# Projection weights split in half chunks, blocks run half by half with the second group's values last, and a ring of eleven weight slots

### What does this kernel compute?

```
h    = rms_norm(x, ab_norm_g)
proj = h @ w_in                       # 1024 x 5632, eleven blocks of 512 columns:
                                      # u, gv (gate values), then q, k, v of groups 0, 1, 2
a    = gelu(proj[..., :1024]); u, v = a[..., :512], a[..., 512:]
a_out = u * (causal(sgu_w) @ layer_norm(v) + sgu_bias)         # per chunk of 128 tokens
for g in 0, 1, 2:                     # windows 128, 512, 2048, rates 1, 4, 16; 8 heads of 64
    q, k = rope(rms_norm(q_g)), rope(rms_norm(k_g))
    o_g, lse_g = attention(q, k, v_g)
b_out = sum over g of softmax(lse)_g * o_g
x = x + concat(a_out, b_out) @ w_out
x = x + swiglu(rms_norm(x))           # 1024 -> 2816 -> 1024
# layer 1: conv mixers C and D, output projection, swiglu again
```

### What was edited?

Six things, all in the first half of layer 0 and in where things lie.

1. The split buffers are `UNITS` = 4 units of 1024 columns with both parts (32 KB a partition in place of 48), and ScalarE and VectorE split unit by unit. The memory goes to the ring: `RING` 8 -> 11. From chunk 22 on (issued when chunk 10 has been split and `TR_A` is done) `gate_raw` is a twelfth slot, used again and again.
2. A block runs half by half (`STEPS`): first half of all its tiles, then second half of all. So a unit is used by all tiles of the block and then free (`unit_done`).
3. The order: v0, q1, q2, q0, k2, k0 and then v2 last, in place of v2, q1, q2, k2, q0, k0, v0.
4. `normalise_kq` takes tiles in pairs, with one inverse square root for both; when, and when the turns come, stands in `NORM_AT` and `TURN_AT`.
5. `amask` is issued at the copy of the third last q or k tile, step 37 of 44, and `scores(0)`, `scores(1)` stand before the last step. The probabilities `sm` and `pT` lie where the high part of the first four row blocks of tokens lay.
6. `x_own` and `x_halo` are loaded late (after the second `w_raw` chunk, when the last k has been scaled), `cat` is two tiles, the late slots are moved: `w_raw` four, `xg_raw` four (the first only after attention), keys and values three, `gate_raw`, then `mid_raw` and `ht_raw`.

```diff
-BLOCKS = [("v", 1), ("gv", 0), ("u", 0), ("k", 1), ("v", 2), ("q", 1), ("q", 2), ("k", 2), ("q", 0), ("k", 0), ("v", 0)]
+BLOCKS = [("v", 1), ("gv", 0), ("u", 0), ("k", 1), ("v", 0), ("q", 1), ("q", 2), ("q", 0), ("k", 2), ("k", 0), ("v", 2)]
...
+STEPS = [(t, half) for b in range(1, len(BLOCKS)) for half in range(2) for t, x in enumerate(TILES) if x[0] == b]
...
+K1, K2, K0, Q0 = (step_of(*x, 1) for x in (("k", 1, 1), ("k", 2, 1), ("k", 0, 1), ("q", 0, 0)))
+NORM_AT = [K1, K1, K1 + 2, K1 + 2, Q0 - 1, Q0 - 1, Q0, K2, K2, K2 + 2, K2 + 2, K0, K0]
+TURN_AT = [K1 + 4, K1 + 5, K1 + 6, K1 + 7, Q0 + 3, Q0 + 4, Q0 + 6, K2 + 4, K2 + 5, K2 + 7, K2 + 8, K0 + 4, K0 + 5]
+MIX_AT = last_step(3, 1)
+A_AT = MIX_AT + 3
...
-RING = 8
+RING = 11
 EXTRA = 7
-SPLITS = 3
+UNITS, UNIT = 4, CHUNK // 2
...
+GATED = 2 * BLOCKS.index(("v", 0)) + 2
...
     order = list(range(RING))
     for c in range(C_OUT):
-        if len(order) == C_OUT - 1 and S_PROBS not in order:
-            order.append(S_PROBS)
-        if order[c] < RING:
+        if order[c] < RING or order[c] == S_GATE:
             order.append(order[c])
-        order += [s for s in opens.get(c, []) if s not in order]
-    order += [S_RAW, S_RAW + 1, S_RAW + 2, S_RAW + 3, S_TOKENS, S_TOKENS + 1]
-    order += [S_RAW + 4, S_RAW + 5, S_TOKENS + 2, S_TOKENS + 3]
-    order += [S_EXTRA + 4, order[C_OUT], S_EXTRA + 5, S_EXTRA + 6, S_PROBS, S_V2]
+        if c == GATED:
+            order.append(S_GATE)
+    order += [S_RAW, S_RAW + 1, S_TOKENS + 1, S_RAW + 2, S_RAW + 3, S_TOKENS + 2, S_TOKENS + 3]
+    order += [S_EXTRA + 4, order[C_OUT], S_EXTRA + 5, S_EXTRA + 6, S_TOKENS]
...
+        def units_at(s):
+            t, half = STEPS[s]
+            b = TILES[t][0]
+            if s != last_step(b, half) or b + 1 == len(BLOCKS):
+                return []
+            return [4 * (b + 1) + 2 * half, 4 * (b + 1) + 2 * half + 1]
...
                 elif old is not None and old < C_OUT:
-                    sp.wait_ge(w_lo_ready, split_count(old))
+                    sp.wait_ge(w_lo_ready, split_count(2 * old + 1))
...
+                elif s == S_TOKENS:
+                    sp.wait_ge(pv_done, HEADS)
+                elif s == S_TOKENS + 1:
+                    sp.wait_ge(*used(C_OUT - 2))
+                elif s in (S_TOKENS + 2, S_TOKENS + 3):
+                    sp.wait_ge(*used(C_OUT - 1))
+                elif S_RAW <= s < S_EXTRA:
+                    sp.wait_ge(*unit_free(2 * C_OUT + s - S_RAW))
...
+                if raw_slot(c) == S_RAW + 1 and before_in_slot(c) is None:
+                    sp.wait_ge(kq_scaled, len(KQ_TILES))
...
+            def split_hi(u):                      # ScalarE; split_lo(u) on VectorE likewise
+                act.wait_ge(*raw_ready(u // 2))
+                act.wait_ge(*unit_free(u))
+                act.activation(part_of(0, u), raw_unit(u), ACT.Copy).then_inc(hi_ready, 1)
...
+            for s, (t, half) in enumerate(STEPS): # ScalarE
+                for u in units_at(s):
+                    split_hi(u)
+                if half == 1:
+                    evacuate(t)
                 for x in turned_at(s):
                     copy_kq(x)
...
+                    if k % 2 == 0 and a == 0:     # TensorE, in project_half
+                        unit_ready(2 * c + k // 2)
...
+            for s, (t, half) in enumerate(STEPS): # TensorE
+                project_half(t, half)
+                for x in turned_at(s):
                     turn_kq(x)
...
+                if s == len(STEPS) - 2:
+                    pe.wait_ge(tr_used, len(KQ_TILES))
+                    scores(0)
+                    scores(1)
...
+            for s in range(len(STEPS)):           # VectorE
+                for u in units_at(s):
+                    split_lo(u)
+                if STEPS[s] == (T_U, 1):
                     for a in range(2):
                         norm_gv(a)
+                if normed_at(s):
+                    normalise_kq(normed_at(s))
```

More of the change, by code:

```diff
@@ L70, with step_of, last_step @@
 T_U = T_GV[-1] + 1
[L71 to L76, removed]
+STEPS = [(t, half) for b in range(1, len(BLOCKS)) for half in range(2) for t, x in enumerate(TILES) if x[0] == b]
+def step_of(kind, g, a, half):
+    return STEPS.index((next(t for t, x in enumerate(TILES) if x[1:] == (kind, g, a)), half))
+def last_step(b, half):
+    return max(s for s, (t, h) in enumerate(STEPS) if TILES[t][0] == b and h == half)
+K1, K2, K0, Q0 = (step_of(*x, 1) for x in (("k", 1, 1), ("k", 2, 1), ("k", 0, 1), ("q", 0, 0)))
[3 more added lines that the diff above has]
+A_AT = MIX_AT + 3
 def last_of_block(t):
@@ L241, in build @@
         with ExitStack() as split:
-            w_hi = alloc(split, "w_hi", [P, SPLITS, CHUNK], F32R)
-            w_lo = alloc(split, "w_lo", [P, SPLITS, CHUNK], F32R)
-        w_raw = alloc(ctx, "w_raw", [P, 2, SPLITS, CHUNK])
+            w_parts = alloc(split, "w_parts", [P, UNITS, 2, UNIT], F32R)
+        w_raw = alloc(ctx, "w_raw", [P, UNITS, CHUNK])
         ring = alloc(ctx, "ring", [P, RING, CHUNK])
@@ L322, in build @@
-            y_out = alloc(late, "y_out", [P, W])
+            with ExitStack() as out_row:
+                y_out = alloc(out_row, "y_out", [P, W])
+            cT = alloc(late, "cT", [P, 4, Q])
+            yT = alloc(late, "yT", [P, 4, Q])
+            c_acc = alloc(late, "c_acc", [P, 4, OWN])
+            with ExitStack() as turned1:
+                h1T = alloc(turned1, "h1T", [P, NF // 2, P])
+            with ExitStack() as conv:
+                taps_dve = alloc(conv, "taps_dve", [P, OWN, C_TAPS])
@@ new lines, in normalise_kq @@
+            def normalise_kq(tiles):
+                n = rows_of(TILES[tiles[0]][1])
+                for j, t in enumerate(tiles):
+                    i, col, hs = KQ_TILES.index(t), stat_col(*TILES[t][1:]), slice(HEADS * j, HEADS * (j + 1))
+                    v.wait_ge(kq_squared, i + 1)
+                    link(v.tensor_reduce(st_m[0:n, hs], sq[0:n, i % 2, :].rearrange("p (h d) -> p h d", h=HEADS), AXX,
+                                         ALU.add))
+                    link(v.tensor_scalar(st_m[0:n, hs], st_m[0:n, hs], rs64[0:n, col:col + 1], EPS, ALU.mult, ALU.add))
+                rsqrt(HEADS * len(tiles), n)
+                for j, t in enumerate(tiles):
+                    i, col, hs = KQ_TILES.index(t), stat_col(*TILES[t][1:]), slice(HEADS * j, HEADS * (j + 1))
+                    if i >= 3:
+                        v.wait_ge(tr_done, tr_kq(KQ_TILES[i - 3]) + 1)
+                    v.scalar_tensor_tensor(out=kn[0:n, i % 3, :].rearrange("p (h d) -> p h d", h=HEADS),
+                                           in0=ps[0:n, bank_of(t), :].rearrange("p (h d) -> p h d", h=HEADS),
+                                           scalar=rstd[0:n, col:col + 1],
+                                           in1=st_y[0:n, hs].unsqueeze(2).to_broadcast([n, HEADS, HEAD]),
+                                           op0=ALU.mult, op1=ALU.mult).then_inc(kq_scaled, 1)
```

324 lines of the change are left out of this document (133 added, 191 removed).

### Where does the old version spend its time?

The page is one execution under the profiler, slowest core; times in us unless marked ns, Lnnn a source line. Parts: engine busy times, 40 slices in busy tenths (PEclk is TensorE's granted clock), DMA queues, the critical chain, the costliest instruction groups (busy, mean ns, idle before and its releaser), DMA issues.

```text
span 416.0 us, 6798 instructions; the slowest of 8 cores (410.2 to 416.0 us)
## 1 busy us (share of the span) xinstructions
PE 394.7 (95%) x2874; PEld 255.2 (61%) x2874; DVE 161.5 (39%) x377; ACT 112.8 (27%) x159; POOL 76.1 (18%) x89
## 2 busy tenths in 40 slices
PE   5999999999989989999999999999999799999955
PEld 5898799999679968746534444543366463334311
DVE  1785599931896799223120101000124933100000
ACT  3691941513721543444302010000011030011000
POOL 1004026530074557200000000000005910000000
PEclk9799999999989999999999999999999969999999
DMA  7999998142683142999999999999999999999992
GB/s 149 321 286 341 327 342 308 45 161 102 210 291 106 25 177 102 290 323 329 340 345 342 344 346 329 321 347 347 340 338 338 345 341 314 344 348 344 346 356 97
DMA packets 20094, 115.96 MB, mean 279 GB/s; under 512 B 2592, under 2 KB 3584, under 8 KB 8416
## 3 DMA queue, kind: packets, MB, share of 16 engines
q1 hardware_dynamic: 19776, 115.13, 82.2%
q10 hardware_dynamic: 288, 0.39, 0.5%
HBM read 115.25 MB, written 0.26 MB: 278 GB/s over the span
## 4 chain that ended last, share of the span: by engine, by line
PE 76%; DMA 12%; DVE 6%; POOL 2%; ACT 2%; issue 1%; SPq 0%; DVEq 0%; ACTq 0%; POOLq 0%
PE ps L1012 18%; PE ps L833 10%; PE ps L1224 10%; PE ps L834 10%; PE ps L835 10%; PE ps L1019 9%; DMA xg_raw<-w_all 8%; PE ps L849 4%; DVE w_lo L1357 3%; DMA kn<-amask_d 2%; POOL taps_pool L613 2%; DMA ring<-w_all 2%; PE ps L962 1%; ACT w_hi L634 1%; PE ps L949 1%; DVE c_acc L1534 1%
## 5 line engine op out<-in xcount | busy, mean ns | idle before, releaser
L833 PE MATMUL ps<-w_hi,xg 128*128 128x512 f32 (+1 forms) x204 | 84.1, 412 | 3.3 <-DVE w_lo L1357 3.3
L834 PE MATMUL ps<-w_hi,xg 128*128 128x512 f32 (+1 forms) x204 | 81.5, 399 | 0.0
L835 PE MATMUL ps<-w_lo,xg 128*128 128x512 f32 (+1 forms) x204 | 81.3, 399 | 0.0
L833 PEld LDWEIGHTS ps<-w_hi,xg 128*128 128x128 f32 (+1 forms) x204 | 52.1, 255 | 8.9 <-issue 4.2
L834 PEld LDWEIGHTS ps<-w_hi,xg 128*128 128x128 f32 (+1 forms) x204 | 52.2, 256 | 4.7
L835 PEld LDWEIGHTS ps<-w_lo,xg 128*128 128x128 f32 (+1 forms) x204 | 52.0, 255 | 5.1
L1357 DVE TENSOR_TENSOR w_lo<-ring,w_hi 128x2048 fp32r<-128x2048 f32 x19 | 43.2, 2286 | 24.6 <-ACT w_hi L634 24.5
L613 POOL TENSOR_TENSOR taps_pool<-cT,vecs 128x992 f32<-128x992 f32 x5 | 13.5, 2733 | 146.1 <-ACT cT L788 145.7
L634 ACT ACTIVATE w_hi<-ring 128x2048 fp32r<-128x2048 f32 x19 | 36.2, 1910 | 10.1 <-PE ps L835 10.1
L583 POOL TENSOR_TENSOR kn<-kn,qkg 128x128 f32<-128x128 f32 (+1 forms) x13 | 21.6, 1664 | 54.8 <-DVE kn L1373 54.8
L1501 DVE SCALAR_TENSOR_TENSOR h<-ps,rstd,sil 128x256 f32<-128x256 f32 (+4 forms) x10 | 4.7, 512 | 56.3 <-PE ps L1012 49.8
(11 more groups left out here) (231 smaller groups left out, 540.3 us busy)
## 6 DMA issues: line engine op xcount, KB each, us to landing
ring<-w_all SPq DMA_DIRECT2D x42, 1024.0 KB, 15.8
w_raw<-w_all SPq DMA_DIRECT2D x23, 1024.0 KB, 25.7
xg_raw<-w_all SPq DMA_DIRECT2D x16, 1024.0 KB, 27.3
extra<-w_all SPq DMA_DIRECT2D x7, 1024.0 KB, 28.3
ring<-w_all SPq DMA_DIRECT2D x9, 768.0 KB, 28.5
xT<-xT_d SPq DMA_DIRECT2D x8, 256.0 KB, 8.7
ring<-w_all SPq DMA_DIRECT2D x8, 256.0 KB, 8.8
ht_raw<-w_all SPq DMA_DIRECT2D x2, 1024.0 KB, 31.9
```

The lines of the kernel that those rows point to most:

```text
L833: pe.matmul(o, x_hi, hi, start=first, stop=False)
L834: pe.matmul(o, x_lo, hi, start=False, stop=False)
L835: return pe.matmul(o, x_hi, lo, start=False, stop=last)
```

### What were the times without the change?

| | |
|---|---|
| time, median of 3 runs | 421.55 us (419.33 to 422.07) |
| the profiled execution | 417.76 us, its span 416.0 us (core 2, the slowest; the eight lie between 410.2 and 416.0) |
| TensorE busy | 394.7 us, 95% |
| VectorE, ScalarE, GpSimd busy | 161.5, 112.8, 76.1 us |
| DMA | 115.96 MB, mean 279 GB/s over the span |
| chain that ended last | PE 76%, DMA 12%, DVE 6%, POOL 2%, ACT 2% |

### What was predicted before the run?

Transfers were taken to end the kernel, with TensorE having only 5.6 us of slack behind them. Projections -4.0, scores and mask +0.7, tail -5.6 sum to -8.9: 421.55 - 8.9 = 412.6, given as 412.5, range 409 to 418.8.

### What happened to the run time?

Faster: a run takes 2.9% less time than it did.

The changed kernel took 408.97 us in the median (408.59 to 419.39, four runs) against 421.5 us (419.33 to 422.07, four runs) of the kernel before on the same chip: a ratio of 0.971, 95% interval 0.966 to 0.977. The highest of the four changed ones was disturbed (one die at a clock of 0.95) and is left out of the ratio. The profiled execution took 408.59 us with a span of 406.8 (core 0). Forecast were 408.9 and 407.1 for it, and 412.5 for the median.

A forecast was written before the change was run, and what follows sets the result against it.

The forecast's parts named there:

- Projections, -4.0: TensorE's two waits for splits and the lower clock behind one, 5.3 us, go; 1.3 put back for remainders.
- second support: Norms in pairs free 13 us of VectorE; a reason given against TensorE stopping for splits at block boundaries (chance 0.08).
- Splits: 1024 column splits in the projections: 1.06 us on ScalarE, 1.22 on VectorE, fitting beside TensorE's work.
- VectorE 10 us less busy: Sign to look for: VectorE's busy time about 10 us less.
- Rotations: First instructions of rotations, held by VectorE's splits, move the turn of q1 by a microsecond at most, within the 1.3.
- The rival of held rotations: Thirteen first instructions up to 2 us longer reach TensorE two or three times: 415.1 us, chance 0.11.
- Scores and mask, +0.7: Around the last projection: +0.9 for the uncovered wait for its evacuation, 0.2 gained by the early mask.
- The ring, 11 us of lead: Deeper ring slots land chunk 50 at most 15.7 - 4.7 = 11.0 us earlier against TensorE's chain.
- 5.6 us of slack: At the tail, TensorE's slack behind the transfers; more can't be had from earlier weights.
- 5 to 6 chunks more at the end of the projections: Transfers 16 to 19 us earlier there, from 3 to 4 ring chunks and late slots opening in v2; attention gives part back.
- The tail, -5.6: TensorE's last chunks no longer wait for their DMA: -5.6 us, lower bound 0 if the lead doesn't come.
- The median, 3.5 us too high: Median forecast 412.5 us, keeping the earlier 3.8 us between profiled execution and median.

The follow-up runs named there:

- a_whole: Changed kernel with splits of whole 2048 column chunks in the same 32 KB of buffers: 436.50 us, 8.2 over the unedited changed kernel.
- a_unpaired: Changed kernel with norms at the same places, but each tile with its own inverse square root: 429.87 us.
- after_again: Changed kernel rerun without edit on another chip, where TensorE's clock fell to 0.81 in stretches: 428.27 us, ratio 0.989 to the kernel before.

### Why was the prediction right, point by point?

- **Projections, -4.0.** -4.1 measured, and in part by luck. The prediction took 5.3 from core 2 and put 1.3 back for remainders. None came: no stop over 0.3 us and no half clock behind one is left. But the 1.7 us for the half clock behind the first stop holds for four of the eight cores before (1, 2, 4 and 5), so the mean had 3.3 + 0.85 us to lose, which is 4.15. a_whole shows that the small buffer needs the halved unit; whether the new order took part in removing the two old stops was not tried; the pairs, named as a second support, are none (a_unpaired).
- **Splits.** Taken as 1.06 and 1.22 us by a line through two sizes. The same columns as the earlier trace rows:

```profile
L1394 DVE TENSOR_TENSOR w_parts<-ring,w_parts x40: 1209/1226/2006, 30.7 to 146.6; 128x1024 fp32r<-128x1024 f32 x40
...
L677 ACT ACTIVATE w_parts<-ring x40: 1044/1061/1065, 29.6 to 145.5; 128x1024 fp32r<-128x1024 f32 x40
```

  The medians are 1.226 and 1.061. The Trainium skill (VectorE: DVE Perf Modes, The TRN2 errata) gives (N + 151) / 0.96 ns for an fp32 tensor_tensor add, measured at 512 and 2048 columns; an estimate from it for 1024 is 1224, and the trace agrees with 1226 for this subtraction. The mean on VectorE is 1.287, as some are stretched to up to 2.0, and 40 x 0.06 makes 2.4 us.
- **VectorE 10 us less busy** was missed: 161.5 to 153.8, 7.7 less. The stretched splits' 2.4 us are the difference. It cost nothing.
- **Rotations.** The rival of held rotations didn't come; the first instruction, columns as in the earlier trace rows:

```profile
L628 POOL TENSOR_TENSOR kn<-kn,qkg x13: 453/464/1462, 76.1 to 155.1; 128x128 f32<-128x128 f32 x10, 96x128 f32<-96x128 f32 x3
```

  The median fell from 2372 to 464 ns, and the longest is 1.46. The rule of the Trainium skill that was set against the change (GPSIMD Engine Reference, 8. Key points) speaks of interfaces shared with VectorE: a split of 1.2 us can't hold a rotation for what one of 2.3 could, but a median at the undisturbed 0.46 also says that few rotations begin beside a split now. Which of the two did more was not tried.
- **Scores and mask, +0.7.** +0.4 by the means, of which the scores are +0.85; the mask was no prize. The first turn came at 176.50 for 176.6.
- **The ring, 11 us of lead.** Mis-sized: chunk 50 lands at L + 45.3 for L + 54.0 before, 8.7 us of lead (7.6 as a mean of the cores), and its own time to landing is 7.1 and not the unloaded 4.7 us that was put in as the end of the queue:

```profile
ring<-w_all SPq DMA_DIRECT2D x1, 1024.0 KB, 7.1
```

  The last chunk lands at 399.8, L + 223.3, 7.1 us of lead, and its matmuls start at 400.59: of the 5.6 us of slack all was gained with under 1 us to spare. The 5 to 6 chunks more at the end of the projections did come, 15.4 for 10.1. The reading that nothing above 5.6 could be had is what made the wrong 11 harmless.
- **The tail, -5.6.** From D on the mean of the cores gives -5.8, so the size is right. That L to the end shows only -4.9 is the 0.9 us more from L to D, a term that the sum did not have. L to the end is 230.3 us on core 0, and 236.1 less 5.6 is 230.5.
- **The median, 3.5 us too high.** The term that missed is none of the kernel's: the 3.8 us between profiled execution and median were carried over and did not return (0.4). The profiled execution was forecast to 0.3 us, closer than the terms deserve: they missed by 0.1 to 0.3 us each, the 0.9 from L to D was not among them, and the slowest cores of the two executions are 9.2 us apart where the means are 8.7.

### What carries over to other kernels?

A stage that stands still for its buffers can still prepare the next one: what helps is how many slots can fill by the time the transfers become the bound, and not an earlier issue within the stage. Before taking a landing as proof, look at its issue too: the same late landing came once from a long queue and once from slots that came free late. When a split buffer shrinks, cut the pieces as well: with the same 32 KB, pieces half as long were worth 8 us. Work moved forward out of a seam may have been its cover; count what lies on both sides of the seam, and look up the duration of a filler before using it.

### What was not expected of the hardware?

- The same program has 0.81 of TensorE's clock in stretches that last mostly 15.1 us on one die of three chips, some 150 us in all, and none on a fourth. The gain of the change is 2.9% on the fourth and 0.8 to 1.1% on the two others where both kernels ran. That a slower TensorE hides its own transfers would explain it; it was not shown.
- Light loads in the tail went with a higher granted clock between L and D (0.915 for 0.902), and that alone is 3.3 us.
- With the stops of a_whole the projections' stretches at 0.81 grew fewer: on core 0 94:118 stood at 1.00, and in after_again, without stops, at 0.89. Part of what a stop costs came back in the clock, so at full clock its 7.8 us in the projections might be more. That wasn't measured.

```profile
94.00:118.00 24.00, 23.89 (x99) 19.56 (x99) 21.10 (x33) 13.59 (x16) 4.61 (x7) 0.89 0.92 309
```

- Eight cores ended between 402.8 and 406.8 us in one execution, with first projection matmuls between 6.7 and 10.0 us: the starts of the cores differ by as much as a term of the sum.
